# A gated delta rule whose block inverses reach PSUM by VectorE's copy instead of TensorE's transposes, with ScalarE's work ahead of it in another order

### What does this kernel compute?

```python
def gated_delta_chunked(q, k, v, beta, g, s0):          # once per direction
    q, k, v, beta, g = map(to_chunks, (q, k, v, beta, g))
    gc = jnp.cumsum(g, axis=-1)
    decay = jnp.exp(jnp.where(incl, gc[..., :, None] - gc[..., None, :], -jnp.inf))
    kk = jnp.einsum("nbhid,nbhjd->nbhij", k, k)
    a_mat = jnp.where(strict, beta[..., :, None] * kk * decay, 0.0) + jnp.eye(CHUNK)
    rhs = jnp.concatenate([v * beta[..., None], k * (beta * jnp.exp(gc))[..., None]], axis=-1)
    sol = lax.linalg.triangular_solve(a_mat, rhs, lower=True, unit_diagonal=True)
    u, w = sol[..., :dv], sol[..., dv:]
    ...
    def step(s, xs):
        v_new = u_c - einsum("bhck,bhkv->bhcv", w_c, s)
        o = einsum("bhck,bhkv->bhcv", qd, s) + einsum("bhij,bhjv->bhiv", qk_c, v_new)
        s = s * al[..., None, None] + einsum("bhck,bhcv->bhkv", kd, v_new)
        return s, o
```

### What does the change do?

In `gdn_project`, ScalarE takes the two Silus of the conditioning rows behind the context's norm, without the table load between; it keeps each second batch of Gram products between two Silus instead of behind both, and stores the beta and gate rows in round 11 instead of behind round 11. VectorE's fifteen steps are spread otherwise, and the other direction's blocks are the ones that are turned.
In `gdn_core`, VectorE copies the loaded blocks into X and TensorE's transposes are gone. In step 0, where the state is zero, the product of keys and state and the remainder are left out, and the inverse is applied to the weighted values directly. In step 5 the state update is left out.

```diff
-        self.start_blocks = [square16(ahead), square16(start[:, 768:1536])]
+        self.start_blocks = [square16(start[:, 0:768]), square16(ahead)]
 ...
                 self.shift_steps(act, jobs[:1], scaled, ready)
-                act.wait_ge(self.mod_row_loaded(0), 32)
-                act.activation(c2_row, c2_row, ACT.Silu).then_inc(c_silu, 1)
-                act.activation(c_row, c_row, ACT.Silu).then_inc(c_silu, 1)
-                act.preload_act_table_set(LN_EXP)
                 act.wait_ge(begun["ctx"], 16)
 ...
                 self.shift_steps(act, jobs[1:], scaled, ready, 1)
+                act.wait_ge(self.mod_row_loaded(0), 32)
+                act.activation(c2_row, c2_row, ACT.Silu).then_inc(c_silu, 1)
+                act.activation(c_row, c_row, ACT.Silu).then_inc(c_silu, 1)
 ...
                         silu(2 * i - 2)
+                        keep_grams(grams_at.get((i, 1), []))
+                        if i == 11:
+                            act.wait_ge(rows_done, 1)
+                            store(2, beta_rows, 16, 0)
+                            act.wait_ge(gate_rows_kept, 3)
+                            store(0, gate_rows, 8, 256)
                         silu(2 * i - 1)
-                    keep_grams(grams_at.get((i, 1), []))
 ...
-                act.wait_ge(rows_done, 1)
-                store(2, beta_rows, 16, 0)
-                act.wait_ge(gate_rows_kept, 3)
-                store(0, gate_rows, 8, 256)
                 keep_grams(grams_at[12, 0])
 ...
-                        dve.tensor_copy(self.start_blocks[0], x[:, 0:3].rearrange("p c r k -> p c k r")).then_inc(starts_made, 2)
+                        dve.tensor_copy(self.start_blocks[1], x[:, 3:6].rearrange("p c r k -> p c k r")).then_inc(starts_made, 2)
-                steps_at = {(13, 0): (0, 3), (13, 1): (3, 4), (13, 2): (4, 5), (14, 0): (5, 7), ...
+                steps_at = {(13, 0): (0, 1), (13, 1): (1, 3), (13, 2): (3, 5), (14, 0): (5, 7), ...
 ... gdn_core, SyncE
-                            sp.wait_ge(s["x"], 8 * (p - 1) + u + 1)
+                            sp.wait_ge(s["xi"], 2 * (p - 1) + u + 1)
 ... TensorE
-                def init(p, u):
-                    pe.wait_ge(start_in[u], 16 * (p + 1))
-                    if p >= 1:
-                        pe.wait_ge(s["xs"], 8 * (p - 1) + 6 + u + 1)
-                    for h in range(4):
-                        mm = pe.matmul(X[u][:, h, :], starts[u][:, h, :], ident, is_transpose=True,
-                                       start=(h == 0), stop=False, skip_group_check=True)
-                    mm.then_inc(s["x"], 1)
 ... keyed()
-                    if p == 0:
-                        pe.wait_ge(s["zero"], 1)
+                    if st == 0:
+                        return
 ...
-                            if k == 0 and p >= 1:
+                            if k == 0 and 1 <= p <= 10:
                                 pe.wait_ge(s["s"], 2 * (p - 1) + u + 1)
 ...
-                            mm = pe.matmul(Y[u][:, h, :], buf[u]["zs"][:, h, :], buf[u]["r"][:, h, :],
+                            mm = pe.matmul(Y[u][:, h, :], buf[u]["zs"][:, h, :], buf[u]["r" if st else "vn"][:, h, :],
                                            start=True, stop=True)
                         mm.then_inc(s["v"], 1)
                     for u in range(2):
-                        if p + 1 < len(pairs):
-                            init(p + 1, u)
-                    for u in range(2):
                         pe.wait_ge(s["vs"], 2 * p + u + 1)
+                        if st == 5:
+                            continue
                         pe.wait_ge(s["pre"], 2 * p + 2)
 ... GpSimd
-                        pool.tensor_tensor(b["kd"], turned_rows(self.knat, c, g), col(self.ee, u, g, c), ALU.mult).then_inc(s["pre"], 1)
+                        if st < 5:
+                            last = pool.tensor_tensor(b["kd"], turned_rows(self.knat, c, g), col(self.ee, u, g, c), ALU.mult)
+                        last.then_inc(s["pre"], 1)
 ... VectorE
+                def init(p, u):
+                    dve.wait_ge(start_in[u], 16 * (p + 1))
+                    if p >= 1:
+                        dve.wait_ge(s["xs"], 8 * (p - 1) + 6 + u + 1)
+                    dve.tensor_copy(X[u], starts[u]).then_inc(s["xi"], 1)
 ... remainder()
+                    if st == 0:
+                        return
 ...
+                for u in range(2):
+                    init(0, u)
 ...
                     if more:
+                        weigh(p + 1, 0)
                         for u in range(2):
-                            weigh(p + 1, u)
-                    for u in range(2):
+                            init(p + 1, u)
+                        weigh(p + 1, 1)
+                    if p == 0:
+                        dve.wait_ge(s["zero"], 1)
+                    for u in range(2) if st < 5 else []:
                         base = 8 * u + 4 * g
                         dve.wait_ge(s["su"], 2 * p + u + 1)
```

More of the change, by code:

```diff
@@ L1027, in substitute @@
                         dve.wait_ge(steps_done, BLK)
-                        dve.tensor_copy(self.start_blocks[0], x[:, 0:3].rearrange("p c r k -> p c k r")).then_inc(starts_made, 2)
-                steps_at = {(13, 0): (0, 3), (13, 1): (3, 4), (13, 2): (4, 5), (14, 0): (5, 7), (14, 1): (7, 8), (14, 2): (8, 9),
+                        dve.tensor_copy(self.start_blocks[1], x[:, 3:6].rearrange("p c r k -> p c k r")).then_inc(starts_made, 2)
+                steps_at = {(13, 0): (0, 1), (13, 1): (1, 3), (13, 2): (3, 5), (14, 0): (5, 7), (14, 1): (7, 8), (14, 2): (8, 9),
                             (15, 0): (9, 12), (15, 1): (12, 13), (15, 2): (13, 15)}
@@ L1149, in gdn_core @@
              ["qk", "min", "exp", "er", "beta", "vb", "pre", "bg", "pt", "y", "yn", "x", "xs", "z", "zs", "zt", "zts",
-              "ks", "r", "v", "vs", "oadd", "su", "om", "s", "zero", "bl", "xo"]}
+              "ks", "r", "v", "vs", "oadd", "su", "om", "s", "zero", "bl", "xo", "xi"]}
         gate_in, beta_in, gram_in, start_in = ([self.sem(f"core_{n}_loaded{u}") for u in range(2)]
@@ L1282, in carried @@
                         if half == 0:
-                            pe.wait_ge(s["r"], 2 * p + 2 - u)
+                            pe.wait_ge(s["r"], 2 * (p - 2) + 2 - u)
                             pe.wait_ge(s["pre"], 2 * p + 2 - u)
@@ L1298, in _ @@
                     mm.then_inc(turned, 1)
-                for u in range(2):
-                    init(0, u)
                 pe.wait_ge(kept_even, 12)
@@ L1329, in _ @@
                         pe.wait_ge(s["xs"], 8 * p + 6 + u + 1)
-                        pe.wait_ge(s["r"], 2 * p + 2)
+                        if st == 0:
+                            pe.wait_ge(s["vb"], 2 * p + 2)
+                        else:
+                            pe.wait_ge(s["r"], 2 * (p - 2) + 2)
                         for h in range(4):
@@ L1371, in gather_x @@
                 def gather_x(p, u, l):
-                    act.wait_ge(s["x"], 8 * p + 2 * (l - 4) + u + 1)
+                    if l == 4:
+                        act.wait_ge(s["xi"], 2 * p + u + 1)
+                    else:
+                        act.wait_ge(s["x"], 6 * p + 2 * (l - 5) + u + 1)
                     for side, kept in ((u, s["xs"]), (1 - u, s["xo"])):
@@ L1426, in _ @@
                     for u in range(2):
-                        act.wait_ge(s["x"], 8 * p + 6 + u + 1)
+                        act.wait_ge(s["x"], 6 * p + 4 + u + 1)
                         act.activation(buf[u]["xs"], X[u], ACT.Copy).then_inc(s["xs"], 1)
@@ L1483, in _ @@
                         if p >= 1:
-                            pool.wait_ge(s["su"], 2 * (p - 1) + u + 1)
+                            if p <= 10:
+                                pool.wait_ge(s["su"], 2 * (p - 1) + u + 1)
                             if seen(p - 1):
@@ L1495, in _ @@
                             pool.wait_ge(s["er"], 2 * p + u + 1)
-                            pool.tensor_tensor(b["qd"], self.qT[:, 4 * g:4 * g + 4, (c - 2) * P:(c - 1) * P], b["er"], ALU.mult)
-                        pool.tensor_tensor(b["kd"], turned_rows(self.knat, c, g), col(self.ee, u, g, c), ALU.mult).then_inc(s["pre"], 1)
+                            last = pool.tensor_tensor(b["qd"], self.qT[:, 4 * g:4 * g + 4, (c - 2) * P:(c - 1) * P], b["er"], ALU.mult)
+                        if st < 5:
+                            last = pool.tensor_tensor(b["kd"], turned_rows(self.knat, c, g), col(self.ee, u, g, c), ALU.mult)
+                        last.then_inc(s["pre"], 1)
                     if p + 1 < len(pairs):
@@ L1526, in remainder @@
                     b, at = buf[u], 8 * u + 4 * g
-                    dve.wait_ge(s["ks"], 2 * p + 2 - u)
+                    if st == 0:
+                        return
+                    dve.wait_ge(s["ks"], 2 * (p - 2) + 2 - u)
                     dve.wait_ge(s["vb"], 2 * p + 2 - u)
```

### Where does the old version spend its time?

How to read it: one execution, slowest core, us unless ns; L and a number is a source line. 1 busy time by engine, 2 the same in 40 slices (tenths; PEclk the granted TensorE clock), 3 DMA queues, 4 the chain that set the end, 5 groups by cost and what they waited for, 6 DMA issues and landing times. The chain is left out here.

```text
span 2704.3 us, 32825 instructions
## 1 busy us (share of the span) xinstructions
PE 2483.8 (92%) x12134; PEld 1598.7 (59%) x12134; DVE 1473.6 (54%) x2956; ACT 571.1 (21%) x1196; POOL 225.1 (8%) x214
## 2 busy tenths in 40 slices
PE   5999789999999999797897999998999997999998
PEld 3888679983888888586543333332786553333332
DVE  3876666666888877675441333335655541333334
ACT  3223246661111100122211000001123311000000
POOL 1000136740000000001000000000000000000000
PEclk8999899999999999898899999999999999999999
DMA  9332354337454376230259999998221259999998
GB/s 392 132 102 73 91 144 127 101 101 273 161 174 169 131 253 211 103 128 37 106 238 417 419 419 419 419 419 334 102 78 47 75 231 416 419 419 419 420 419 350
DMA packets 171643, 641.52 MB, mean 237 GB/s; under 512 B 34688, under 2 KB 66000, under 8 KB 121552
## 3 DMA queue, kind: packets, MB, share of 16 engines
q1 hardware_dynamic: 156464, 607.65, 58.6%
q0 software_dynamic: 6080, 22.10, 2.1%
q10 hardware_dynamic: 8928, 9.54, 1.0%
HBM read 619.39 MB, written 19.83 MB: 236 GB/s over the span
## 5 line engine op out<-in xcount | busy, mean ns | idle before, releaser
L535 PE MATMUL bank<-arena 128*128 128x256 f32 x1776 | 415.3, 388 | 28.8 <-ACT arena L503 13.8
L3474 PE MATMUL bank<-arena 128*32 128x512 f32 (+2 forms) x2048 | 405.0, 608 | 32.0 <-DMA arena<-in_w 19.3
L535 PEld LDWEIGHTS bank<-arena 128*128 128x128 f32 x1776 | 340.8, 194 | 100.4 <-issue 37.1
L3474 PEld LDWEIGHTS bank<-arena 128*32 128x32 f32 (+2 forms) x2048 | 134.3, 131 | 277.7 <-issue 266.9
L3502 PE MATMUL bank<-arena 128*32 128x512 f32 (+2 forms) x1024 | 211.9, 640 | 33.9 <-DMA arena<-in_w 30.8
L3516 PE MATMUL bank<-arena 128*128 128x512 f32 x448 | 219.6, 614 | 5.5 <-DVE arena L3637 1.8
L271 PE MATMUL bank<-arena 128*128 128x512 f32 (+1 forms) x608 | 211.6, 503 | 0.9 <-PEq L2913 0.9
L3651 DVE SCALAR_TENSOR_TENSOR arena<-bank,arena 128x512 f32<-128x512 f32 x224 | 168.3, 751 | 73.4 <-PE bank L3516 61.4
L3502 PEld LDWEIGHTS bank<-arena 128*32 128x32 f32 (+2 forms) x1024 | 69.7, 136 | 171.4 <-issue 167.3
L271 PEld LDWEIGHTS bank<-arena 128*128 128x128 f32 x608 | 114.4, 189 | 94.5 <-issue 87.4
L3516 PEld LDWEIGHTS bank<-arena 128*128 128x128 f32 x448 | 71.3, 188 | 151.6 <-DVE arena L3651 90.0
(11 more groups left out here) (511 smaller groups left out, 3640.0 us busy)
## 6 DMA issues: line engine op xcount, KB each, us to landing
arena<-in_w SPq DMA_DIRECT2D x384, 1024.0 KB, 24.6
arena<-in_dense SPq DMA_DIRECT2D x180, 512.0 KB, 4.5
arena<-in_mods SPq DMA_DIRECT2D x128, 512.0 KB, 4.6
arena<-core_rows SPq DMA_DIRECT2D x48, 256.0 KB, 4.3
core_starts<-arena POOLq DMA_DIRECT2D x12, 516.0 KB, 13.2
arena<-core_grams SPq DMA_DIRECT2D x24, 256.0 KB, 6.1
arena<-core_starts SPq DMA_DIRECT2D x24, 256.0 KB, 7.0
arena<-in_xT SPq DMA_DIRECT2D x2, 2048.0 KB, 10.4
```

What stands on the lines that cost most here:

```text
L535: mm = pe.matmul(out, w[:, k, :], x[:, k, :], start=(k == 0), stop=(k == K1 - 1))
L3474: mm = pe.matmul(self.bank[2 + t][part, :], xT[i % 2][:, 2 * q + k, part], w[j][:, k, t, :], start=(q == 0 and k == 0), stop=(q == 3 and k ...
```

### What were the times without the change?

| | before |
|---|---|
| median of three runs | 2700.41 us (2698.37 to 2707.64) |
| profiled execution, its own time | 2706.11 us |
| span of its trace | 2704.3 us |
| TensorE busy | 2483.8 us, 92% |
| VectorE busy | 1473.6 us, 54% |
| ScalarE busy | 571.1 us, 21% |
| GpSimd busy | 225.1 us, 8% |
| `gdn_project` in the trace | from about 35 to 361 us |
| the twelve pairs of `gdn_core` | from about 381 us to about 602 us |

### Did it help?

Faster: a run takes 1.1% less time than it did.

| | before | after |
|---|---|---|
| median | 2699.39 us (2694.36 to 2707.64, 4 runs) | 2671.52 us (2669.38 to 2672.84, 4 runs) |
| profiled execution, its own time | 2706.11 us | 2672.26 us |
| span of its trace | 2704.3 us | 2670.5 us |

The kernel after takes 0.9888 of the time before, with a 95% interval of 0.9873 to 0.9903. The profiled executions lie 33.8 us apart, further than the medians (27.9 us), because the profiled one of before lies 6.7 us above its median.

What follows compares the result with a forecast made beforehand. TensorE, or what it waits for, was taken to bound each of three places: projection start, projection end and recurrence. The terms 6.5 + 9 + 5.3 + 3.5 = 24 us gave 2677 us, range 2663 to 2690.

Steps and rivals of the forecast that it cites:

- The context norm: Start of the projection: TensorE's 10.17 us wait before the sum of squares goes nearly whole; net gain 6.5 us.
- The price of 3.7 us: Start of the projection: Silus and modulation loads come some 9 us later, so VectorE should wait a few us.
- The end of the projection: Rounds 12 to 14: Gram products ahead of the late filtered row, earlier decays, fewer substitution steps before round 14; 9 us.
- The copies: Recurrence: eight transposes of 1.04 us go from each pair of steps; 0.75 us for seven pairs, 5.3 us.
- a wait for ScalarE's copy of the new values: Recurrence: without transposes TensorE must wait a little for this copy, so 0.75 us a pair was counted.
- the floor in the first two steps: Recurrence: loads and GpSimd's chain run nearly as long as TensorE in the first two steps; little more gain there.
- The left-out products: Recurrence: last step's state products, 1.95 us a pair, and first step's keyed products; about 3.5 us after new waits.
- The forecast's way to a slower kernel: Late modulation loads take back the first gain, copies lengthen eleven pairs by 1.4 us; about 2707 us, chance of slower 0.04.

### Why was the prediction right in its direction, and where its steps missed?

The main cause of the shorter time is the new order of the work in the projection, and not VectorE's copies: all edits of the projection together, with the recurrence as it was, bring 18.4 us (ratio 0.9934, interval 0.9918 to 0.9951). Three places gain, and their gains add: ScalarE's Silus behind the context norm, alone, bring 8.5 us (ratio 0.9968, interval 0.9958 to 0.9978); the end of the projection the rest of the 18.4 us, about 9.9 us, to some 5 us either way by the two intervals; VectorE's copies in place of the transposes, alone, 6.4 us (0.9974, 0.9964 to 0.9985); the left-out products, alone, 2.2 us, which the runs do not tell from nothing (0.9991, 0.9981 to 1.0001). That is 18.4 + 6.4 + 2.2 = 27.0 us of the 27.9 us between the medians. The forecast was 24 us, hence 2677 us (2700.4 less 24 is 2676); 2671.52 us was measured. By medians three of its four terms were too small and one too large, and the steps behind some of them missed.

The context norm. The forecast gave it 6.5 us: the wait of 10.2 us that TensorE had in front of the sum of the squared context goes, less 3.7 us because the modulation loads behind the Silus come later. With the Silus alone moved the gain was 8.5 us, with an interval of 5.9 to 11.3 us that holds the forecast too; the failed step shows in the traces. The wait went whole: the sum moved from 62.2 to 51.8 us. The price of 3.7 us was the step that failed: the loads came less late than the Silus. The Silus moved by 8.0 us (54.44 to 62.48 us), but the loads behind them by only 4.2 us (65.31 to 69.46 us), since the store that stands between the two landed in 4.4 us in the median instead of 8.0 us, and the loads themselves in 4.6 instead of 6.9 us. From the store's issue to the loads' it was 5.9 us instead of 9.8 us; with the Silus in the new place it was 5.5 to 6.1 us in all three kernels, in the old place 9.8 to 13.9 us in all five. The DMA engines moved 419 GB/s while the store was under way before (55.5 to 63.5 us) and 334 GB/s after (63.5 to 68 us); that they were less full at the later time fits, but was not tried. The first VectorE work that needs the loads started 10.6 us earlier than before (73.98 instead of 84.54 us), with no wait in front of it. Before, 19.2 us lay between the loads' issue and that work; after, 4.5 us, just about what they take to land. Loads 9 us later, as forecast, would not have been in time; so the slack was used up, and that it was just enough was not worked out ahead. The other half of the term, the wait itself, was read from one profile in which it was long: in the five kernels with the Silus in the old place it was 10.17, 9.23, 9.96, 6.05 and 7.59 us, 8.6 us in the mean, as the conditioning rows land at different times. That is close to the 8.5 us measured.

The end of the projection. The forecast was 9 us, and about 9.9 us came. It named the two waits of TensorE that shrank (5.40 us in front of round 12's Gram products to none, 5.59 us in front of round 14 to 1.66 us), but not what happened between them. GpSimd's decays, the factors that VectorE's block inverses need, now start at 283.58 instead of 308.14 us, and meet an earlier filtered row of VectorE: that row took 8.92 us where one without GpSimd beside it takes 4.18 us, and TensorE waited 4.38 us behind it. The collision has moved from one row to another (8.43 us there, with a wait of 3.67 us), it has not gone. From the products in front of round 12's to the last ones of the projection the traces differ by 10.7 us (280.78 to 351.11 us before, 267.32 to 327.00 us after). The waits there make 8.3 us of it (14.66 to 6.33 us), and the rest, 2.3 us, lies in how long TensorE's products take behind a wait, which the forecast did not count. Behind the 5.40 us sixteen Gram products took 3.78 us, at a granted clock of 0.50 from 293 to 297 us, the lower of the two levels; without that wait they took 1.95 us, at 1.00 from 274 to 279 us, and this with the eight products after them is worth 5.80 - 3.52 = 2.28 us from start to start. It falls the other way too: behind the new 4.38 us sixteen products took 6.62 us, at 0.53 from 292.6 to 299 us, and behind the old 3.67 us they took 5.42 us. So the 9 us were near in part by luck.

The parts of this place do not simply stand beside each other in the traces: with the Gram products' order changed alone, the wait in round 12 shrank to 3.17 us, but the one in front of round 14 grew to 10.22 us, because VectorE's first work with the decays began only when they were done, and only 2.4 us remained, which the runs do not tell from nothing. With the stores earlier as well that wait is gone. By medians the two parts alone give 2.4 + 5.6 = 8.0 us and 9.9 us together, a difference that the intervals do not tell from nothing.

The copies. The forecast was 0.75 us for seven pairs, 5.3 us, and "little more" in the first two steps, because the loads for the next pair and GpSimd's chain of work on them run nearly as long as TensorE there. The size per pair was right (0.77 us in the later ones), but not for the reason given, a wait for ScalarE's copy of the new values: the rows show no such wait with the copies alone, and the transposes, 1.04 us by their row, took only 0.88 us of the stream (501.03 to 501.91 us). The failed step was the floor in the first two steps. With the copies alone the first four intervals between pairs shrank by 0.8 us as well, 3.3 us together, of which the first pair, 1.2 us longer, gave some back. The loads' own rhythm shortened with it: SyncE issued those of two pairs at 393.33 and 409.03 us, 15.70 us apart, where before it was 397.83 and 414.34 us, 16.51 us apart. They wait for work of ScalarE that stands behind TensorE's; that link is read from the program and was not tried by itself. If that link is the cause, the loads were no floor because the engine that was shortened releases them. With the copies alone the recurrence, from its first product to its last output product, took 7.5 us less in the trace; the timed runs show 6.4 us (interval 4.1 to 9.7 us). VectorE pays nothing for the copies: two take 1.27 us, in time it had idle. The Trainium skill says in VectorE: DVE Perf Modes, section "Why PSUM operands drop a tier", that an operand in PSUM keeps a float32 operation in the plain mode; the trace agrees, as a copy of 128x512 elements (0.64 us) is hardly shorter than a two-input operation of that shape (0.69 us).

The left-out products, those with the zero state in the first step and the state update in the last. The forecast was 3.5 us. Alone they shorten the recurrence by 5.1 us in its profile (2.2 us in the timed runs), but on top of the copies by only 2.3 us (212.4 us with the copies alone to 210.1 us with the whole change). The timeline of the kernel after, GpSimd, ScalarE and TensorE in the second pair, shows why:

```profile
383.93 1.27 POOL L1452 TENSOR_TENSOR arena<-arena 128x512 f32<-128x512 f32 x1 [2.66 <-DMA arena<-core_grams]
...
387.72 0.63 ACT L1384 ACTIVATE arena<-arena 128x512 f32<-128x512 f32 x1 [2.17 <-POOL arena L1464]
...
388.89 2.05 PE L1338 MATMUL bank<-arena 128*128 128x128 f32 x16 [1.91 <-ACT arena L1430]
```

The first interval between pairs fell to 14.39 us (15.69 us with the copies alone). In the second GpSimd waits 2.66 us for the load of the Gram blocks, ScalarE waits for GpSimd's decays, its copy of the new values comes late, and TensorE waits 1.91 us for that copy; the second interval is 17.80 us, against 15.69 us with the copies alone. Here the loads and GpSimd's chain do bound the pair, as the forecast had it, once TensorE has run ahead of them. So the two terms of the recurrence, 5.3 and 3.5 us, came out as 6.4 and 2.2 us, and their sum is near because the two misses cancel.

The forecast's way to a slower kernel, 2707 us by late modulation loads together with copies that lengthen eleven pairs, fell at both points: no wait for those loads, and, with the copies alone, eleven shorter intervals between pairs.

What stays open: 0.9 us by medians (2.8 us if the five single edits are added), within the intervals of the runs, and how the stores and the spread of VectorE's steps share their 5.6 us, as they were not tried apart. The single profiles are no finer: from the products right behind the context norm (L863) to the recurrence's first transposes, where their programs are the same but for the copy that turns one direction's blocks, four kernels took 281.9 us (before), 281.9 us (left-out products alone), 278.7 us (Silus alone) and 278.8 us (copies alone).

### What carries over to other kernels?

In a change of several parts, cost each part by the wait it takes away, and not by how prominent it is: here two thirds of the gain came from the order of the work in the projection, a quarter from the copies. Read a wait from more than one profile if what ends it is a load: here one and the same wait was 6.05 to 10.17 us. An engine that was given earlier data starts earlier, and its collisions move with it; look for the place where it lands. Before a wait is taken as a floor, ask whether what releases it gets shorter itself.

### What did the hardware show that was not expected?

GpSimd and VectorE hold each other up. Four filtering operations of 128x770 elements take VectorE 4.18 us alone and 8.92 us beside GpSimd's decays, and those take 1.48, 1.48 and 2.90 us alone and 1.80, 2.19 and 3.51 us beside VectorE. The Trainium skill says in SBUF — State Buffer, section "Who interferes with whom", that a VectorE instruction with two inputs in SBUF contends with a GpSimd instruction that reads SBUF, and that the ports they share are an exclusive lock. The trace agrees with the first. As to the second, the two lengths alone add to 10.04 us and both were done in 8.92 us, so the two rows did not run strictly one after the other.

The granted clock of TensorE is not the same behind the same wait. In the profile before, behind a wait of 2.29 us in the projection's round 10, it was 0.91 from 230 to 250 us, so for part of the stretch the lower of the two levels, and eight products took 3.20 us; with the copies alone the same wait was followed by 1.00 and 1.90 us. This is part of why the profiled execution of before is a long one.

The time until a load's data land varied by several microseconds between profiles whose code is the same up to there: the first Silu, which waits for the conditioning rows, began at 54.44 us before, at 52.65 us with the Gram products' order changed alone and at 50.44 us with the copies alone. Where the Silus stand behind the context norm, the sum of squares began at 51.3 to 51.8 us in all three kernels.
